# Third mixer of a four-layer transformer pair: the linear attention's small steps moved between the steps of the neighbouring projections

**Profiler page.** One profiled execution on the slowest core, in us unless ns is written; L12 is line 12 of the kernel. 1 busy time (PEld: TensorE's weight loads), 2 busy tenths in 40 slices (PEclk: granted clock), 3 DMA queues, 4 the chain that ended last, 5 costly groups with the idle time before them and its releaser, 6 DMA issues.

```text
span 1103.6 us, 19151 instructions
## 1 busy us (share of the span) xinstructions
PE 1063.2 (96%) x7946; PEld 989.7 (90%) x7946; DVE 724.3 (66%) x1354; ACT 540.9 (49%) x936; POOL 16.9 (2%) x30
## 2 busy tenths in 40 slices
PE   9999899999999989999999999999999999999996
PEld 9988799999999977778999999999887779897996
DVE  5798677555557789985865555588546656745563
ACT  5544555455445436663554445445424546333763
POOL 0000000000001000000000000000000001000000
PEclk9999999999999989999999999999989999999998
DMA  8543225545552441113465545424324314332211
GB/s 318 191 158 142 89 109 190 205 179 192 194 191 86 179 154 39 40 39 127 187 216 175 182 189 191 153 78 154 115 77 138 116 39 162 144 121 109 77 39 39
DMA packets 23222, 152.30 MB, mean 138 GB/s; under 512 B 2552, under 2 KB 4744, under 8 KB 5600
## 3 DMA queue, kind: packets, MB, share of 16 engines
q1 hardware_dynamic: 21488, 146.01, 36.9%
q10 hardware_dynamic: 1248, 3.35, 0.8%
q0 software_dynamic: 400, 1.72, 0.5%
HBM read 150.00 MB, written 1.07 MB: 137 GB/s over the span
## 4 chain that ended last, share of the span: by engine, by line
PE 77%; DVE 14%; ACT 6%; issue 2%; DMA 1%; ACTq 0%; DVEq 0%
PE psum L2347 72%; DVE weights_split L1328 4%; ACT weights_split L778 2%; DVE c_stat L1492 1%; DVE c_raw L1486 1%; ACT d_prob L1139 1%; PE psum L2818 1%; PE psum L2820 1%; DMA residual<-x_t_dram 1%; ACT c_prob L906 1%; DVE d_stat L2051 1%; PE psum L2846 1%; DVE c_q_parts L1725 0%; DVE c_prob L1498 0%; DMA weight_ring<-weights_dram 0%
## 5 line engine op out<-in xcount | busy, mean ns | idle before, releaser
L2347 PE MATMUL psum<-operand_high,weights_split 128*128 128x256 f32 (+1 forms) x2416 | 465.7, 288 | 4.5 <-DVE operand_low L1374 1.8
L1328 DVE TENSOR_TENSOR weights_split<-weight_ring,weights_split 128x1024 fp32r<-128x1024 f32 x273 | 331.1, 1225 | 203.5 <-ACT weights_split L778 202.3
L778 ACT CAST weights_split<-weight_ring 128x1024 fp32r<-128x1024 f32 x273 | 282.6, 1046 | 224.5 <-PE psum L2347 217.6
L2347 PEld LDWEIGHTS psum<-operand_high,weights_split 128*128 128x128 f32 x2416 | 383.1, 190 | 8.7 <-DVE operand_low L1374 2.6
L2347 PE MATMUL psum<-operand_low,weights_split 128*128 128x256 f32 (+1 forms) x1208 | 342.6, 284 | 0.0
L2347 PEld LDWEIGHTS psum<-operand_low,weights_split 128*128 128x128 f32 x1208 | 229.2, 190 | 1.3
L2347 PE MATMUL psum<-hidden_high,weights_split 128*128 128x256 f32 x1024 | 184.5, 280 | 0.0
L2347 PEld LDWEIGHTS psum<-hidden_high,weights_split 128*128 128x128 f32 x1024 | 157.8, 188 | 0.2
L2347 PE MATMUL psum<-hidden_low,weights_split 128*128 128x256 f32 x512 | 143.1, 280 | 0.0
L2347 PEld LDWEIGHTS psum<-hidden_low,weights_split 128*128 128x128 f32 x512 | 96.0, 188 | 0.2
L2347 PE MATMUL psum<-weights_split,operand_high 128*128 128x512 f32 x224 | 75.2, 418 | 0.0
(11 more groups left out here) (364 smaller groups left out, 1368.3 us busy)
## 6 DMA issues: line engine op xcount, KB each, us to landing
weight_ring<-weights_dram SPq DMA_DIRECT2D x136, 1024.0 KB, 4.8
constants<-constants_dram ACTq DMA_DIRECT2D x1, 2152.0 KB, 8.8
d_bias<-by_distance_dram POOLq DMA_DIRECT2D x1, 1664.0 KB, 7.6
weight_ring<-weights_dram SPq DMA_DIRECT2D x2, 512.0 KB, 6.5
out_t<-squares SPq DMA_DIRECT2D x2, 512.0 KB, 3.0
constants<-constants_dram SPq DMA_DIRECT2D x1, 945.0 KB, 9.7
residual<-x_t_dram ACTq DMA_DIRECT2D x3, 256.0 KB, 7.6
params<-params_dram ACTq DMA_DIRECT2D x1, 315.0 KB, 7.9
```

The costliest lines, as they stand in the source:

```text
L778: nc.scalar.copy(high, raw).then_inc(s.weights_rounded, 1)
L1328: nc.vector.tensor_tensor(rest, raw, high.bitcast(F32), ALU.subtract).then_inc(s.weights_split, 1)
L2347: return pe.matmul(out, lhs, rhs, start=start, stop=stop, skip_group_check=True)
```

**Starting point.**

- median of 3 runs: 1106.22 us
- the profiled execution's own time: 1104.96 us
- its span: 1103.6 us
- TensorE products busy: 1063.2 us (96%)
- VectorE busy: 724.3 us (66%)
- ScalarE busy: 540.9 us (49%)
- share of TensorE in the chain that ended last: 77%
- mean granted TensorE clock: 0.987

**Computes.**

```python
def layer_ab(h, w_in, gate_w2, gate_b, w_out, rel_bias, chunk, valid, topk):
    aq, ak, av, ag, iq, ik, iw, bq, bk, bv, bg, ba = split_cols(h @ w_in, SPLIT_AB)
    oa = dsa_attention(...)                       # top-k of an index score, then attention
    ob = gla_chunked(f(bq, B_HEADS), f(bk, B_HEADS), f(bv, B_HEADS), hd(log_a, B_HEADS))
    ob = head_rms(ob).reshape(bsz, P, -1).astype(h.dtype) * jax.nn.silu(bg)
    return jnp.concatenate([oa, ob], axis=-1) @ w_out

def gla_chunked(q, k, v, log_a):
    ...
    att = jnp.where(causal, jnp.einsum('bhncd,bhnsd->bhncs', q_t, k_t), 0.0)
    o_intra = jnp.einsum('bhncs,bhnse->bhnce', att, v)
    contrib = jnp.einsum('bhncd,bhnce->bhnde', k * jnp.exp(b_last - bcum), v)
    decay = jnp.exp(b_last[:, :, :, 0, :])
    def step(S, inp):
        dec, con = inp
        return S * dec[..., None] + con, S
    _, S_before = lax.scan(step, S0, (decay, contrib))        # over chunks
    o_inter = jnp.einsum('bhncd,bhnde->bhnce', q_t, S_before)
    return from_chunks(o_intra + o_inter)
```

**Change tried.** The turns, scores and new states no longer stand between the four units of `b_ak` but each ahead of one of their steps, and the first two outputs stand ahead of the first two steps of `b_av`, where the other two stood ahead of steps 2 and 4. The bank plan, the other engines' programs and every instruction's operands stay as they are.

```diff
-        turn(0)
-        attend(0)
-        turn(1)
-        attend(1)
-        unit("b_ak", 0)
-        turn(2)
-        attend(2)
-        turn(3)
-        attend(3)
-        attend(4)
-        unit("b_ak", 1)
-        new_state(0)
-        new_state(1)
-        new_state(2)
-        new_state(3)
-        unit("b_ak", 2)
-        unit("b_ak", 3)
-        out(0)
-        out(1)
+        steps = {(0, 0): (turn, 0), (0, 1): (attend, 0), (0, 3): (turn, 1), (0, 4): (attend, 1), (0, 6): (turn, 2),
+                 (1, 0): (attend, 2), (1, 2): (turn, 3), (1, 3): (attend, 3), (1, 5): (attend, 4),
+                 (2, 1): (new_state, 0), (2, 4): (new_state, 1), (2, 7): (new_state, 2), (3, 3): (new_state, 3)}
+        for m in range(4):
+            def step_between(k):
+                if (m, k) in steps:
+                    step, c = steps[m, k]
+                    step(c)
+            unit("b_ak", m, step_between)
 
         def heads_between(k):
+            if k in (0, 1):
+                out(k)
             if k == 2:
                 out(2)
                 head_sums("g", 0, 0, T2)
```

**Forecast.** TensorE, never short of work (0.31 us idle), was taken to bound the kernel. Bare waits of 1.6 + 5.2 = 6.8 us, with no net clock change, took 1106.2 to 1113 us, range 1109.5 to 1116.5.

**Outcome.** The kernel now needs 1.4% more time.

The changed kernel takes 1121.14 us (median of 3 runs, 1120.31 to 1123.33) against 1106.22 us: ratio 1.0137, 95% interval 1.0108 to 1.0165, 14.9 us slower. The forecast was slower, but 1113 us, and its range ended at 1116.5. The profiled execution took 1121.14 us, its span 1119.8 us; the one before had a span of 1103.6 us.

What follows compares the result with a forecast made beforehand.

Steps and rivals of the forecast that it cites:

- Two bare bank waits: TensorE idles 1.9 us before the first keys' product (1.6 more than before) and 5.2 us before the chosen values' product.
- No engine's slack gives it back: After the change, no other engine's slack recovers the 6.8 us, since what follows hangs on TensorE's outputs.
- The small steps between products for nothing: Steps spread between TensorE's products: the sum, 1.6 + 5.2 us, held no term for them.
- The clock: no net change: TensorE's granted clock around the outputs: 5.0 us lost before, 4 to 6 us after, so no net change.
- The rival, that the spread outputs alone hold the clock down: Experiments' theory, no chance given: outputs set singly between projection steps hold the clock down; 1114 us with both waits covered.

Runs made afterwards that it cites:

- the wait of 3.25 us: Kernel before with only the first two outputs moved between the first steps of the chosen values' product (wait forecast 3.1 us): 1113.55 us, ratio 1.0052.

**Why the time was 1121 us and not 1113.**

**The main cause.** The change is 14.9 us slower (1121.14 against 1106.22 us) mainly because it put a projection's wait for its PSUM banks ahead of the small products that used to cover it. TensorE stood idle for 5.29 us, its clock fell to half in that idle time, and the work behind ran long at half. With that one wait covered, everything else still spread (the first output ahead of the projection, and VectorE emptying the last two keys' products before the splits and the selection), the kernel took 1112.3 us, 1.0041 times the kernel before; with both bank waits covered 1107.6 us, 1.0010 (0.9992 to 1.0028), against 1.0137 (1.0108 to 1.0165) for the change. The four kernels, each as its ratio to the kernel before on the same chip:

| | second wait bare | second wait covered |
|---|---|---|
| first wait bare | 1.0137 (the change) | 1.0041 |
| first wait covered | 1.0125 | 1.0010 |

Across a row the second wait is worth 0.0096 and 0.0115, 10.6 and 12.7 us, two to two and a half times its own idle time. Down a column the first is worth 0.0012 and 0.0031, 1.3 and 3.4 us. With the second wait bare that is inside the measurement's spread (the interval with the first wait covered is 1.0071 to 1.0179). Covering the second wait took two edits together, the output's place and VectorE's order, and they were not tried apart.

**Two bare bank waits, right.** The prediction read from the plan of the banks and the programs' order that the first keys' product would wait bare for ScalarE, 1.9 us, and the chosen values' product for VectorE, 5.2 us. The trace has 1.97 and 5.29 us. It also named why VectorE would be late: its program takes the last new state before two weight splits, the selection and the last two keys, and that state had moved to within five steps of the fourth product's end.

**No engine's slack gives it back, right.** In the profiled executions the sparse attention's first scores come 16.3 us later and the spans differ by 16.2 us.

**The small steps between products for nothing, wrong by 1.3 us.** The sum held no term for it. With the first wait covered, at the full clock throughout, the stretch of the keys' products took 1.3 us longer for the same work. This and the fall of the clock near 791 are the main reasons why the fourth keys' product ended at 811.72 us and not at the forecast 808.7. The second wait kept its length all the same, because VectorE's last state came later by as much.

**The clock: no net change, wrong by about 8 us. This is the step that failed.** The prediction counted 4 to 6 us lost after the change against 5.0 before, and so put the clock's term of its sum at nothing. The traces from 786 to 866 show 5.1 us of clock missing before and 14.2 under work after (each microsecond counted with the share of the clock that was not granted in it), which cost 8.0 us of the 16.2 between the two profiled executions. By the medians, 14.9 us apart, 6.7 are left for it once the waits (6.95) and the small steps (1.3) are taken off. The prediction saw that idle time followed by an output is sparse, but held the loss to what the old kernel showed, as if each fall were over when products ran again. The trace shows a longer course. The clock is 1.00 until 814, with TensorE idle since 811.72, and 0.50 when work begins at 817.01. The first output then takes 5.5 us (817.01 to 822.52) where one at the full clock takes 3.3 (844.96 to 848.25). After some 3 us at the full clock, slow outputs and the single steps between them went on at half from 829 to 841 with TensorE never idle. Near 791 the clock was down behind the 1.97 us wait, 791 to 794, a fall that the prediction did not have at all.

**How much the clock costs differs from execution to execution.** With the first wait covered and the second as long as in the change (5.29 us), the traced execution left 2.8 us for the clock and took 1116.5 us; the four executions of that kernel took from 1114.5 to 1125.1. The fall behind the 1.97 us wait also came in only two of the four traces that have this wait. So the 8.0 us belong to one execution. That a loss beyond the idle time goes with the second bare wait is shown by the medians: 10.6 and 12.7 us for 5.29 us of idle time.

The Trainium skill (TensorE: Matmul & The Clock Gate, section "HAM oscillation — how this bites in real kernels") says that waits between bursts of products put the array back to half rate, so that every burst starts slow. The stall at 811.72 agrees: the clock went from 1.00 to 0.50 within it. The falls at 828 to 829 in the changed kernel, and at 811 in the kernel before, came with TensorE busy throughout, each time within an output's small products.

**The rival, that the spread outputs alone hold the clock down, falls.** With all outputs one to a step but both waits covered the clock was down in two short stretches, and the time was that of the kernel before: 1107.6 us, where this theory needed 1114. Likewise, with only the first wait bare, the spread outputs (1.0041) and the first two outputs in one block (1.0031) lie within each other's intervals.

**What stays open.** Whether the spacing makes the loss worse once the stall is there: with the stall kept and both outputs in one block behind it the kernel took 1118.1 us, ratio 1.0097 (1.0061 to 1.0132), which overlaps the change's 1.0108 to 1.0165. The traces do not lean either way: with the outputs in one block 8.5 us of clock are missing over 786 to 866, and with the outputs spread 15.3 in the changed kernel but again 8.5 with the first wait covered. It is also open what decides between a short and a long course of the clock behind the same wait, and why the kernel with the second wait alone covered took 1112.3 us in the median when its profiled execution took 1108.4.

**What to carry to other kernels.**

Before moving small work inside a projection, write down which bank waits stand at the projection's head and what covers them now; a step that moves from ahead of a wait to behind it bares the wait, and the plan and the other engine's program order priced the wait itself to within 0.2 us here (1.9, 5.2 and 3.1 us forecast, 1.97, 5.29 and 3.25 measured). Price an idle stretch of some microseconds on TensorE at about twice its length where small products follow it, as an estimate from this kernel (5.29 us cost 10.6 to 12.7, and 3.25 us cost 6.6), and look for the wait before the spacing. Do not read the clock's price from one trace. When an emptying gates TensorE, set it ahead of the splits and selections that have time.

**What the runs showed of the hardware.**

- The granted clock fell with TensorE at rest: 1.00 at 812 to 814 and 0.50 at 815 to 817. It was not back until 825, 8 us after work resumed. All three traces with the 5.29 us wait have this fall; with the wait of 3.25 us the clock was still at full when work resumed at 810.07 and at half from 811.
- It also fell with TensorE "100% busy": in the kernel before at 811, after 4 us of products of 128x64 and smaller. It was back at 818, 3 us into products of 128x512.
- Half the clock does not double everything: a pair of 128x64 products starts 0.62 us after the last at half and 0.36 us at full, 1.7 times; a whole output takes 5.5 against 3.3 us.
- The same program meets the clock differently from run to run. Four traces have the 1.97 us wait ahead of the same products; the clock is at half from 791 to 794 in two of them (the change, and both outputs put back) and stays at full in the other two. Ahead of 786 us, where TensorE runs the same instructions in all eight kernels, 5.1 us of clock are missing in five traces, 8.5 in one and 10.2 in two. The Trainium skill (TensorE: Matmul & The Clock Gate, section "What's actually happening") says that the window over which the gate judges activity runs freely and does not start over with the kernel, so that the point of change varies. The traces agree that it varies; they do not show why.
